# Two transformer blocks on one core: ScalarE's order in the second block's first columns, and identity products in TensorE's waits

## What was changed

ScalarE's loop in `FirstOfBlock2` takes the high parts of tile t ahead of the square of tile t+1. `keep_clock` puts n products of the identity with itself, into a bank that is free there, into TensorE's program at the places shown; their results are not read.

```diff
+def keep_clock(pe, v, bank, n):
+    for _ in range(n):
+        pe.matmul(v.bank[bank][:, 0:P], v.ident[:, :], v.ident[:, :], start=True, stop=True)
...
     def tensor(self, pe):                      # FirstColumns
+        keep_clock(pe, self.v, 7, self.SPARE[0])
         self.turn(pe, 0)
+        keep_clock(pe, self.v, 7, self.SPARE[1])
         for t in range(NT):
             self.multiply(pe, t)
 class FirstOfInput(FirstColumns):
+    SPARE = (20, 10)
 class FirstOfBlock2(FirstColumns):
+    SPARE = (38, 10)
...
         for t in range(NT):                    # FirstOfBlock2.scalar
+            self.act_high(act, t)
             if t + 1 < NT:
                 self.square(act, t + 1)
-            self.act_high(act, t)
-            if t + 1 < NT:
                 self.root(act, t + 1)
             if t:
                 self.take(act, t - 1)
...
             pe.wait_ge(ones_set, 1)            # router_stage
+            keep_clock(pe, v, 7, 32)
             pe.wait_ge(chosen, 1)
...
+            keep_clock(pe, v, 7, 20)
             for a in range(TOPK * NT):
                 pe.wait_ge(hot_made, a + 1)
...
             mm.then_inc(slotted, 1)
+            keep_clock(pe, v, 7, 6)
...
+            keep_clock(pe, v, 5, 25)           # experts_stage
             pe.wait_ge(x_in[0], 16)
             turn_x(0)
+            keep_clock(pe, v, 5, 5)
             pe.wait_ge(x_lo, 2)
...
             up(n_loops, 9, 1, b_h3)
+            keep_clock(pe, v, 5, 4)
             turn_h(b)
+            keep_clock(pe, v, 5, 9)
             pe.wait_ge(hidT_lo, b + 1)
             pe.wait_ge(y_read, 2 * b + 2)
             down(n_loops, 10)
             down(n_loops, 11)
+            keep_clock(pe, v, 5, 18)
```

## The computation

```python
def reference(x, ...):
    # first_block: rms_norm, gated linear recurrence (HGRN2) and differential attention,
    # projections, then a mixture of experts (top group, top 2 of 8 experts, blocks of 128 rows)
    x = first_block(x, ...)
    return second_block(x, ...)

def second_block(x, ...):                       # x: (1, 1024, 1024) float32
    xn = rmsnorm(x, attn_norm_g)
    proj = jnp.einsum('bsd,de->bse', xn, w_in)  # first 512 columns: "qa"
    ...
    x = x + jnp.einsum('bse,ed->bsd', mixed, w_out)
    hn = rmsnorm(x, mlp_norm_g)
    hid = jnp.square(jax.nn.relu(jnp.einsum('bsd,df->bsf', hn, w_up)))
    return x + jnp.einsum('bsf,fd->bsd', hid, w_down)
```

## Where the time went without the edit

| | |
|---|---|
| median of 3 runs | 2900.33 us (2893.34 to 2900.47) |
| the profiled execution | 2893.54 us, span 2891.7 us, mean granted clock 0.972 |
| TensorE busy | 2706.9 us, 94% |
| VectorE busy | 1505.2 us, 52% |
| ScalarE busy | 1200.8 us, 42% |
| second block's first columns | turns from 1567.3 us to 1625.0 us |
| router and start of the experts | 923 us to 966 us |

### Profiler output for the unedited kernel

One profiled execution on the slowest core, in us unless ns is written; L12 is line 12 of the kernel. 1 busy time (PEld: TensorE's weight loads), 2 busy tenths in 40 slices (PEclk: granted clock), 3 DMA queues, 4 the chain that ended last, 5 costly groups with the idle time before them and its releaser, 6 DMA issues. The chain is left out here.

```text
span 2891.7 us, 36680 instructions
## 1 busy us (share of the span) xinstructions
PE 2706.9 (94%) x13602; PEld 2248.9 (78%) x13602; DVE 1505.2 (52%) x2332; ACT 1200.8 (42%) x1930; POOL 538.1 (19%) x439
## 2 busy tenths in 40 slices
PE   7999999988997899999996898789999999999999
PEld 6887766777886688888885787688887888888887
DVE  5770374466424888888886586456533112022021
ACT  3111243566422677777774211566422213122130
POOL 0222212100220222222220121000021222222221
PEclk9999999998998899999998999899999999999999
DMA  3124124202451799999994320000121111111112
GB/s 130 44 80 131 55 67 148 91 34 68 147 195 73 258 374 382 388 377 373 371 368 179 116 56 22 1 1 1 58 82 37 55 48 44 55 48 51 48 48 80
DMA packets 134423, 374.90 MB, mean 130 GB/s; under 512 B 24081, under 2 KB 46353, under 8 KB 109713
## 3 DMA queue, kind: packets, MB, share of 16 engines
q1 hardware_dynamic: 117056, 339.48, 33.3%
q0 software_dynamic: 10656, 20.99, 2.0%
q10 hardware_dynamic: 6576, 12.58, 1.2%
HBM read 341.54 MB, written 49.28 MB: 135 GB/s over the span
## 5 line engine op out<-in xcount | busy, mean ns | idle before, releaser
L626 POOL TENSOR_TENSOR w_lo<-w_raw,w_hi 128x512 fp32r<-128x512 f32 (+2 forms) x252 | 315.5, 1257 | 1511.1 <-ACT w_hi L605 1510.2
L605 ACT ACTIVATE w_hi<-w_raw 128x512 fp32r<-128x512 f32 (+2 forms) x252 | 148.3, 599 | 852.1 <-PE banks L678 832.3
L2374 DVE TENSOR_TENSOR w_lo<-w_raw,w_hi 128x2048 fp32r<-128x2048 f32 x192 | 437.2, 2293 | 66.1 <-ACT w_hi L2308 60.3
L2308 ACT ACTIVATE w_hi<-w_raw 128x2048 fp32r<-128x2048 f32 x187 | 355.8, 1925 | 39.4 <-PE banks L2433 39.4
L678 PE MATMUL banks<-act_hi,w_hi 128*128 128x512 f32 x768 | 300.9, 392 | 5.7 <-POOL w_lo L626 2.4
L678 PE MATMUL banks<-act_lo,w_hi 128*128 128x512 f32 x768 | 300.0, 391 | 0.0
L678 PE MATMUL banks<-act_hi,w_lo 128*128 128x512 f32 x768 | 299.9, 391 | 0.0
L678 PE MATMUL banks<-w_hi,act_hi 128*128 128x512 f32 (+1 forms) x576 | 217.9, 378 | 7.2 <-DVE act_lo L1712 3.3
L678 PE MATMUL banks<-w_lo,act_hi 128*128 128x512 f32 (+1 forms) x576 | 217.5, 378 | 0.0
L678 PE MATMUL banks<-w_hi,act_lo 128*128 128x512 f32 (+1 forms) x576 | 217.5, 378 | 0.0
L2431 PE MATMUL banks<-w_hi,xT 128*128 128x512 f32 x512 | 206.1, 403 | 1.4 <-DVE xT L2379 1.4
(11 more groups left out here) (494 smaller groups left out, 5464.1 us busy)
## 6 DMA issues: line engine op xcount, KB each, us to landing
w_raw<-in_w SPq DMA_DIRECT2D x192, 1024.0 KB, 7.3
w_raw<-in_w_in SPq DMA_DIRECT2D x72, 256.0 KB, 2.7
w_raw<-in_w_up SPq DMA_DIRECT2D x64, 256.0 KB, 2.8
w_raw<-in_w_down SPq DMA_DIRECT2D x64, 256.0 KB, 2.7
scratch_gateT<-gate_staged SPq DMA_DIRECT2D x32, 256.0 KB, 2.1
gate<-scratch_gateT SPq DMA_DIRECT2D x32, 256.0 KB, 3.3
gate_raw<-in_w_in SPq DMA_DIRECT2D x15, 512.0 KB, 4.6
y_rows<-scratch_y SPq DMA_DIRECT2D x7, 1024.0 KB, 5.0
```

The costliest lines, as they stand in the source:

```text
L605: act.activation(v.w_hi[:, i % RING, :cols], v.w_raw[:, i % RING, :cols], ACT.Copy).then_inc(hi_done, 1)
L626: pool.tensor_tensor(v.w_lo[:, i % RING, :cols], v.w_raw[:, i % RING, :cols], v.w_hi[:, i % RING, :cols].bitcast(F32), ALU.subtract).then_ ...
L2308: act.activation(hi[c % SLOTS][:, :], raw[c % TILES][:, :], ACT.Copy).then_inc(hi_done, 1)
L2374: dve.tensor_tensor(lo[c % SLOTS][:, :], raw[c % TILES][:, :], hi[c % SLOTS][:, :].bitcast(F32), ALU.subtract).then_inc(lo_done, 1)
```

## A guess before measuring

TensorE was taken to bound most of the kernel. Terms of 11 + 1.5 + 1.7 + 0.9 = 15 us off 2900.3 us gave 2885 us; with 2893 us also seen before, the forecast was 2884 us, range 2875 to 2890 us.

## Timing with the edit

The edit hardly moved the run time (-0.46%).

The kernel takes 2882.69 us (median of 7 runs, 2879.06 to 2884.01) against 2894.85 us for the kernel before in the same comparison (7 runs, 2891.73 to 2900.47). The ratio is 0.9954, 95% interval 0.9944 to 0.9964: by it 13 us less, by the medians 12.2 us. The profiled execution has a span of 2880.8 us, 10.9 us under the 2891.7 us of before.

A forecast was written before the change was run, and what follows sets the result against it.

The forecast's parts named there:

- The row cycle: Second block's first columns: high parts ahead of ScalarE's square cut each row from 8.09 to 6.5 us, 11 us with the first row.
- the first row: Second block's first columns, first row: about 1.5 us less, counted inside the 11 us.
- The gain of the 38 products: Identity products ahead of the second block's first columns: their gain overlaps the first row's, already counted in the 11 us.
- The experts' end: At the end of the experts, about eight cold products become warm, for 1.5 us.
- The experts' start: At the start of the experts, ten products become warm and the turn of 1.98 us shortens: 1.7 of at most 2.7 us.
- The input's first columns: Identity products at the input's first columns give some 0.6 us, since VectorE's next norm is the limit there.
- The router: Identity products at the router give 0.3 us, since VectorE is its chain.
- The 38 products in the wait ahead of the second block's first turn: In the wait of 18.30 us, cold for 3.7 us then warm, they cost an estimated 10.4 us and fit.
- The strongest way to the other side: Products never warm the clock and overrun waits by some 13 us, something else holds the row cycle: 2908 us; slower 0.03.
- The sum of 15 us: Whole kernel: 11 + 1.5 + 1.7 + 0.9 = 15 us saved, all on TensorE's path.

## Afterwards

### Why the prediction was right, and where its steps were off

The forecast was 2884 us, in a range of 2875 to 2890 us; 2882.69 us was measured. That the two lie 1.3 us apart is in part luck. The forecast took 15 us off a median of 2900.3 us from 3 runs. Over 7 runs the kernel before took 2894.85 us, and the gain was 12.2 us by the medians, 13 us by the ratio: a base 5.5 us too high and a gain 2 to 3 us too large partly cancelled.

**The row cycle, forecast to fall from 8.1 to 6.5 us and to give 11 us: right, and ScalarE's order is the main cause of the gain.** From the first to the last turn of the second block's first columns, called the loop here, the kernel took 57.7 us before and 45.6 us after. With ScalarE's order alone changed it took 47.1 us, with the identity products alone 57.7 us. Before, ScalarE squared the next tile (1.06 us) ahead of the high parts, and VectorE, whose own work fills the rest of the cycle, waited 1.70 us in every row. In the row at 1592 us the turn was over 2.2 us before the high parts began (1592.88 and 1595.09 us), so TensorE was not what ScalarE waited for; the prediction said so without a row that shows it, and the trace bears it out. After, VectorE doesn't wait for high parts and its low parts start 6.40 us apart. Six such cycles went from 48.5 to 38.5 us, 10.1 us less where 9.6 us were forecast; the other 2.0 us of the loop, forecast as 1.5 us at the first row, came mostly because the first low parts started 2.25 us behind the first turn instead of 4.16 us, and with the order alone, on a cold clock, it was already 2.38 us. By time, the order alone gives a ratio of 0.9975 (0.9962 to 0.9988), the products alone 0.9996 (0.9983 to 1.0008), both together 0.9954 (0.9944 to 0.9964): 7 us of the 13 us need nothing but the order, and by time the products showed a gain only behind it, of 6.4 us by the medians (2889.07 to 2882.69 us).

**The gain of the 38 products, said to be counted inside the 11 us: right for the loop, and it needs the order.** Both changes together shorten the loop by 1.5 us more than the order alone (warm, that is at a granted clock of 1.0, products of 128x512 start 0.23 us apart; cold, at 0.5, 0.43 us), as the second turn comes 6.5 us behind the first instead of 8.3 us. With the old order the same warm clock gives the loop nothing, because VectorE still waits 1.70 us in each row behind ScalarE's square.

**The experts' end, 1.5 us: the size was right for that one pair of traces, but the step took a cold spell of one execution for a fixed cost.** The stretch from the last turn of the hidden rows to the second block's root table fell from 18.3 to 16.7 us. But in the kernel with ScalarE's order alone changed, which has no identity product and the same waits of 0.87 and 2.23 us, it was 16.8 us, with the products of the third weight matrix warm throughout; before, these products had a mean granted clock of 0.77 over 7.5 us. So the low clock there does not come in every execution. All four traces with identity products there were warm (granted clock 1.00, stretch 16.7 to 16.8 us). That fits products that keep the low clock away, but with one cold and one warm trace without them it is not shown. The Trainium skill, "TensorE: Matmul & The Clock Gate", section "What's actually happening", says that the window in which TensorE's activity is judged is free-running and doesn't reset when the kernel starts, which is why the moment of the change to the upper clock varies. If the fall of the clock follows the same window, the same wait can end warm or cold; the two traces fit that but don't prove it.

**The experts' start, 1.7 us: too large, 0.5 us was measured** (from ScalarE's first weight tile to the first turn of the hidden rows, 25.7 to 25.2 us). The forecast warned that the identity products might still run when the gathered rows land, and allowed too little for it. The 25 products there took 7.57 us, and the turn of the rows began 7.6 us behind ScalarE's first weight tile instead of 5.4 us. With 12 products instead of 25 it was 5.4 us again and the gain was 1.7 us (25.7 to 24.0 us), though the time, 2883.88 us, doesn't show it.

**The input's first columns, 0.6 us: nothing.** The identity products of the input ran, TensorE then idled 2.07 us in front of the first low parts, and the real products were cold again all the same. **The router, 0.3 us: 0.1 us**, since VectorE is its chain. Without the identity products at both places the kernel takes 2882.0 us, ratio 0.9945 (0.9928 to 0.9962), no slower.

**The 38 products in the wait ahead of the second block's first turn, estimated at 10.4 us and said to fit: right.** They took 10.35 us, and the turn began 0.2 us behind the end of the normed rows (1566.16 and 1565.97 us).

**The strongest way to the other side: neither half of it came.** It had the products never warm the clock and overrun their waits by some 13 us, and the row cycle held by something else than ScalarE's order. But in the wait ahead of the second block's first turn the clock reached 1.00 while the 38 products ran, the 25 at the experts' start overran by about 2.2 us and the router's 32 by 0.2 us, and the order alone shortened the loop. Its 2908 us fits 13 us on top of some 2895 us, not on top of the 2900.3 us that the sum started from.

**The sum of 15 us.** The touched stretches of the profiled pair fell by 15.2 us (12.1 + 1.6 + 0.5 + 0.9 + 0.1), where 0.9 us is the way to the second block's first turn, which was not forecast. That this meets the 15 us is luck in the small terms: the loop gave 1.1 us more and that way 0.9 us, the experts' start 1.2 us, the input 0.6 us and the router 0.2 us less. Untouched stretches took 4.5 us back, and the time ahead of the first one gave 0.3 us, which leaves the span's 10.9 us (all rounded). Across the six traces, of the kernels before and after and of four with parts of the change, the untouched attention of the second block alone took between 257.4 and 264.6 us. So a gain of some us per stage is read from the stage, and only their sum from the time. Which of the small ones a typical execution has stays open.

### What to carry to other kernels

When two engines hand a tile back and forth, put the operation that the other engine waits for ahead of one that only the next round needs: here 1.06 us of one engine moved out of a loop gave 10.6 us over a stage of eight rows, at no cost that the runs show; it also freed VectorE of the first half of the high parts, which is why each row gained 1.7 us. Products that only keep the clock up pay where the real products behind them are on the path and their count fits the wait; here, 25 instead of 12 cost 1.2 us of one stage, and those in front of a last idle stretch of 2 us brought nothing. Judge each place by its own stretch in several traces, since a cold spell in a single trace may be missing from the next.

### What was not expected of the hardware

- The same idle of TensorE ended at either clock level: waits of 0.87 and 2.23 us with a burst of four transposes between them were followed by some 3 us of cold products in one trace (granted clock 0.77 over 7.5 us) and by warm ones throughout in another (1.00).
- At the first block's start, 20 identity products from 3.68 us on, a turn and 10 more until 14.6 us did not keep the clock up over 2.07 us of idle: the real products behind it started 0.43 us apart.
- The second block's attention, which no change touched, differed by 7 us between traces with the clock at its start: over its first 100 us the mean granted clock was 0.84 to 0.88 in the three short ones and 0.76 to 0.80 in the three long ones, and 1.00 in all behind that.
- With 38 identity products at its start, the second block's first two loads were issued in 0.80 us in all four traces, and VectorE did not wait for the second one. In the two traces without them the issue took 1.09 and 1.16 us, and VectorE waited 1.42 and 2.08 us for the second load. The first turn came 8.9 to 9.1 us behind the root table's first use against 9.9 and 10.7 us. What joins the two was not tried.
